# Projecting the second half of the value columns inside the first attention steps of a two-block transformer kernel

### Which function is being tuned?

```python
def diff_split(dq):
    q, k, v = jnp.split(dq, (DIFF_QK, 2 * DIFF_QK), axis=-1)
    ...
def diff_attention(q, k_all, v_all, lam):
    s = jnp.einsum('bhmqd,bhmkd->bhmqk', q, k_all).astype(jnp.float32) * ATTN_SCALE
    pr = jax.nn.softmax(s, axis=-1)
    a = pr[:, :, 0] - lam * pr[:, :, 1]
    return jnp.einsum('bhqk,bhke->bhqe', a.astype(v_all.dtype), v_all)

def diff_mixer(dq, dq_c, p, lam_init, cos, sin, need_ctx):
    q, k, v = diff_split(dq)
    q_c, k_c, v_c = diff_split(dq_c)
    q, k = apply_rope(q, cos, sin), apply_rope(k, cos, sin)
    ...
    k_all = jnp.concatenate([k_c, k], axis=3)
    v_all = jnp.concatenate([v_c, v], axis=2)
    ...
# dq = (h @ p['w_in'])[..., RWKV_COLS:], dq_c the same of the context
```

### Which lines change?

The last two pieces of `diff_projection`, columns 256 to 511 of the values, leave it. They are made in `diff_attention` as six token tiles: tile 0 ahead of the first scores, and tile u+1 in step u, between the scores and the turning. They alternate between banks 6 and 7. VectorE copies tile u-1 to the values at the end of its step u, and a tile from the third on waits for the copy of the tile two before it. The first value product of head 0 waits for all six copies. The rotations are spread otherwise over the remaining pieces, the projection becomes a soft phase, and TensorE waits for its other engines after tile 0.

```diff
-    halves = [("q", b) for b in range(4)] + [("k", b) for b in range(4)] + [("v", c, t) for c in range(2) for t in range(2)]
+    halves = [("q", b) for b in range(4)] + [("k", b) for b in range(4)] + [("v", 0, t) for t in range(2)]
...
-    turned_at = {4: (0,), 5: (1,), 6: (2,), 7: (3,), 8: (4, 5), 9: (6,), 10: (7,)}
+    turned_at = {4: (0,), 5: (1, 2), 6: (3,), 7: (4,), 8: (5, 6), 9: (7,)}
+    k.diff = {"t0": t0, "read": read, "rotated": turned, "roped": roped}
...
-    return Phase("diff_projection", sync=sync, tensor=tensor, vector=vector, scalar=scalar)
+    ph = Phase("diff_projection", sync=sync, tensor=tensor, vector=vector, scalar=scalar)
+    ph.soft = True
+    return ph
...
     def values(pe, h, keys):
+        if h == 0 and 0 in keys:
+            pe.wait_ge(late_read, 10 + TT)
         if 0 in keys:
...
+    A, C = view(M, A_A, KD, S), k.ctxT
+    late_read, late_done, roped = (k.diff[x] for x in ("read", "rotated", "roped"))
+    late_bank = lambda t: k.bank[6 + t % 2][:, 0:256]
+
+    def late_values(k, pe, t):
+        if t == 0:
+            pe.wait_ge(roped, 7)
+            k.late_tile = k.pe_stream.take(KD, 256)
+        elif t == 1:
+            pe.wait_ge(roped, 8)
+        else:
+            pe.wait_ge(late_read, 10 + t - 1)
+        src, c = (C, t * P) if t < 2 else (A, (t - 2) * P)
+        mm = block_token(pe, late_bank(t), lambda q: src[:, q, c:c + P], k.late_tile, KD)
+        mm.then_inc(late_done, 1) if t < TT - 1 else mm.then_inc(k.half_done, 2)
+
     def tensor(k, pe):
+        late_values(k, pe, 0)
+        settle(k, pe, "diff_projection")
         for u in range(N + 2):
...
                 scores(pe, u, 1)
+            if u < TT - 1:
+                late_values(k, pe, u + 1)
             if h >= 0 and step < 3:
...
                 dve.scalar_tensor_tensor(out=pr[:, 0, :], in0=pr[:, 1, :], scalar=r, in1=pr[:, 0, :],
                                          op0=ALU.mult, op1=ALU.subtract).then_inc(ready, 1)
+                if u <= TT:
+                    dve.wait_ge(*((late_done, 8 + u) if u < TT else (k.half_done, 2 * (k.diff["t0"] + 6))))
+                    ins = dve.tensor_copy(V[:, u - 1, 256:512], late_bank(u - 1))
+                    ins.then_inc(late_read, 1)
                 if i == 3:
```

### What does the profiler show before the change?

One profiled execution on the slowest core, in us unless ns is written; L12 is line 12 of the kernel. 1 busy time (PEld: TensorE's weight loads), 2 busy tenths in 40 slices (PEclk: granted clock), 3 DMA queues, 4 the chain that ended last, 5 costly groups with the idle time before them and its releaser, 6 DMA issues.

```text
span 2597.8 us, 45302 instructions
## 1 busy us (share of the span) xinstructions
PE 2469.0 (95%) x19512; PEld 1922.4 (74%) x19512; DVE 1340.1 (52%) x2575; ACT 516.9 (20%) x1040; POOL 127.6 (5%) x106
## 2 busy tenths in 40 slices
PE   8979999999999999999998999999888899999998
PEld 5945888888686547888885564557888846888887
DVE  5534655533544426555433246466666536777633
ACT  2122001000102421010001014223434222122101
POOL 0000000000000000000000000002322200000000
PEclk9988999999999999999999989999999999999999
DMA  5324223234222013332334200300000033222132
GB/s 169 122 81 130 78 85 98 74 82 119 67 66 66 1 61 103 97 98 72 83 89 144 72 33 1 103 17 3 4 4 4 4 98 122 73 98 97 50 86 77
DMA packets 222174, 190.27 MB, mean 73 GB/s; under 512 B 8712, under 2 KB 220073, under 8 KB 221977
## 3 DMA queue, kind: packets, MB, share of 16 engines
q1 hardware_dynamic: 221682, 187.29, 23.2%
q10 hardware_dynamic: 294, 0.09, 0.0%
HBM read 185.25 MB, written 2.10 MB: 72 GB/s over the span
## 4 chain that ended last, share of the span: by engine, by line
PE 88%; DVE 5%; issue 1%; ACT 1%; SPq 1%; DMA 1%; POOL 1%; POOLq 0%; DVEq 0%; ACTq 0%
PE psum L1631 31%; PE psum L1852 14%; PE psum L512 8%; PE psum L2712 6%; PE psum L1129 4%; PE psum L1343 3%; PE psum L1340 3%; PE psum L3267 2%; PE psum L543 2%; PE psum L1065 1%; PE psum L2263 1%; PE psum L2719 1%; PE psum L534 1%; PE psum L2281 1%; PE psum L1108 1%
## 5 line engine op out<-in xcount | busy, mean ns | idle before, releaser
L1631 PE MATMUL psum<-sbuf 128*128 128x256 f32 x3696 | 804.1, 381 | 3.8 <-DMA sbuf<-in_w_up_dram 1.9
L1631 PEld LDWEIGHTS psum<-sbuf 128*128 128x128 f32 x3696 | 707.1, 191 | 100.3 <-issue 2.4
L1852 PE MATMUL psum<-sbuf 128*128 128x256 f32 x1716 | 370.9, 379 | 0.0
L1852 PEld LDWEIGHTS psum<-sbuf 128*128 128x128 f32 x1716 | 326.6, 190 | 43.8
L1715 DVE TENSOR_TENSOR sbuf<-sbuf,psum 128x256 f32<-128x256 f32 x462 | 177.8, 417 | 200.2 <-PE psum L1631 198.9
L512 PE MATMUL psum<-sbuf 128*128 128x512 f32 (+3 forms) x688 | 245.6, 514 | 0.3 <-issue 0.3
L2712 PE MATMUL psum<-sbuf 64*64 64x64 f32 (+1 forms) x5952 | 211.8, 225 | 31.0 <-DVE sbuf L3104 10.2
L2712 PEld LDWEIGHTS psum<-sbuf 64*64 64x64 f32 x5952 | 196.3, 137 | 44.0 <-issue 23.4
L512 PEld LDWEIGHTS psum<-sbuf 128*128 128x128 f32 (+2 forms) x688 | 127.9, 187 | 109.2 <-issue 102.2
L1888 DVE TENSOR_TENSOR sbuf<-sbuf,psum 128x256 f32<-128x256 f32 x84 | 34.1, 419 | 217.2 <-PE psum L1852 216.8
L427 POOL TENSOR_TENSOR sbuf<-sbuf 128x512 f32<-128x512 f32 x30 | 37.8, 1278 | 1898.4 <-DVE sbuf L413 1898.2
(11 more groups left out here) (286 smaller groups left out, 2763.0 us busy)
## 6 DMA issues: line engine op xcount, KB each, us to landing
sbuf<-in_w_mod_dram SPq DMA_DIRECT2D x24, 1024.0 KB, 5.1
sbuf<-in_w_ffn_gate_dram SPq DMA_DIRECT2D x22, 1024.0 KB, 5.5
sbuf<-in_w_ffn_up_dram SPq DMA_DIRECT2D x22, 1024.0 KB, 7.7
sbuf<-in_w_ffn_down_dram SPq DMA_DIRECT2D x32, 704.0 KB, 5.6
sbuf<-in_w_up_dram SPq DMA_DIRECT2D x22, 1024.0 KB, 7.1
sbuf<-in_w_out_dram SPq DMA_DIRECT2D x12, 1024.0 KB, 7.7
sbuf<-in_w_in_dram SPq DMA_DIRECT2D x12, 1024.0 KB, 5.5
sbuf<-in_w_down_dram SPq DMA_DIRECT2D x16, 704.0 KB, 5.9
```

The costliest lines, as they stand in the source:

```text
L1631: mm = pe.matmul(bank, w[:, q, :], rhs[:, q, :], start=q == 0, stop=q == 3)
L1852: mm = pe.matmul(bank_of(g, p), wt[:, q, :], rhs_of[p][:, q, :], start=q == 0, stop=q == UNITS - 1)
```

### How fast was the old version?

| What | Value |
| --- | --- |
| median of 3 runs | 2602.45 us (2601.07 to 2602.95) |
| the profiled execution, its own time | 2599.62 us |
| its span | 2597.8 us |
| TensorE busy (matmul) | 2469.0 us, 95% of the span |
| VectorE busy | 1340.1 us, 52% |
| ScalarE busy | 516.9 us, 20% |
| chain that ended last, PE share | 88% |
| mean granted TensorE clock | 0.979 |

### Faster or slower?

Slower: a run takes 0.72% more time than it did.

The changed kernel took 2620.86 us (median of 4 runs, 2617.99 to 2623.84) against 2602.06 us before (4 runs, 2601.07 to 2602.95): a ratio of 1.0072, interval 1.0055 to 1.009, or 18.8 us longer. The execution profiled after the change took 2623.84 us, the slowest of its four, with a span of 2622.0 us and a mean granted clock of 0.975 against 0.979 (the granted clock is the share of TensorE's full clock that it got, here as a mean). TensorE executed 19512 matmul instructions both times, busy for 2476.1 us (before 2469.0); VectorE was busy for 1340.1 us both times. So hardly any work was added; time was.

A forecast was written before the change was run, and what follows sets the result against it. TensorE was taken to bound the projection, and exchanges between TensorE, VectorE and ScalarE the attention steps. A loss of 5.3 us at full clock plus 7 us for low clock made 12 us: 2614 us, range 2604 to 2625.

The forecast's parts named there:

- the first scores would come 18.4 us earlier: Start of the attention: with 96 matmul instructions out of the projection, first scores start at 1511.9 instead of 1530.26.
- the tile in step u waits for a copy: Attention steps: tile u+1 waits for VectorE's copy of tile u-1, starting 5.9 us into step u, about 4.2 idle.
- The sum at the full clock: First scores to step 7: 57.3 us, so step 7 starts at 1569.2 instead of 1563.91, 5.3 us lost.
- The term that was mis-sized: Attention steps: gaps of 4.2 us lower the granted clock; two tiles at half clock, 3.5 us each, cost 7 us more.
- The way to faster that was named: Attention steps: early copies, TensorE never waits, steps cost 5.1 to 5.9 us, about 15 us gained, 2587 us; faster 0.10.

### Why was the prediction right, and where it was off?

The main cause of the 18.8 us is the place of one short copy. In each of steps 1 to 4, TensorE waited for a bank that VectorE emptied only at the end of its own step: 16.0 us of idle TensorE for four copies of 0.42 us, with 3.0 us more in step 6. In these five steps the granted clock was 0.68 to 0.85. With nothing but the copy moved to the front of VectorE's step, the same change made the kernel faster than before, 2592.24 us or a ratio of 0.9955.

The account, in us, goes by four traces. From the first score to step 7 it is 33.65 before, 67.18 in the changed kernel, 57.73 in one with filler matmuls, whose output nothing uses, in the gaps of steps 1 to 4, and 39.91 in one with the copy first. The last two still hold some low clock. With the gaps filled, the value product and the turning of step 6 take 4.26 us, against 2.57 before; without these 1.69 it would be 56.04. With the copy first, steps 5 and 6 take 12.21, against 8.99 before; without these 3.22 it would be 36.69. Both are estimates from these rows.

| Part | How it is worked out | us |
| --- | --- | --- |
| first scores earlier | from the rotation after the tenth piece: 1530.26 - 1506.33 = 23.93 before, 1513.88 - 1508.97 = 4.91 after; less 0.86 for the rotation that moved ahead of this mark | -18.2 |
| the tiles' work in steps without the wait, clock full | 36.69 - 33.65 | +3.0 |
| the wait for the copy, clock full | 56.04 - 36.69 | +19.4 |
| the low clock up to step 7 | 67.18 - 56.04 | +11.1 |
| the low clock from step 7 on | 63.74 - 60.49 | +3.3 |
| sum | | +18.6 |

That the sum is so near to the 18.8 us between the medians is in part luck. The two traced executions differ by 24.2 us in span; 1.8 of the rest lie ahead of this stretch and 3.8 behind it, where the three traced kernels with the tiles do the same work and yet differ among themselves by up to 2.1 and 3.2 us. The work of the five tiles in the steps, some 3.65 us each, costs so little because these steps had 4.55 us of idle TensorE and a clock of 0.75 before the change, where steps 0 to 4 with the copy first ran without a gap at 1.00.

Point by point:

- That the first scores would come 18.4 us earlier held: 18.2 us.
- That the tile in step u waits for a copy standing behind both maxima and the combination held. It was forecast to start 5.9 us into the step, with 4.2 us idle; it started at 5.55, with 4.0 idle. The copy itself was rightly 0.4 us (0.42); the handover was 0.05 us instead of 0.2, and scores to first maximum 1.59 instead of 1.7.
- The sum at the full clock, 57.3 us from the first score to step 7, was 1.3 us too high: the kernel with filler matmuls took 57.73 us, 56.04 without the low clock in its step 6.
- The term that was mis-sized is the clock. It was put at 7 us, two tiles' worth; it cost 11.1 us up to step 7. All four waiting tiles were slow (6.30, 5.41, 6.57 and 5.35 us instead of 3.72), and the value product of step 6 took 3.78 us instead of 1.98. A further 3.3 us were lost after step 7, which the prediction had left at its old speed. The predicted 2614 us is 6.9 below the 2620.86 measured; the clock makes 7.4, and the sum at the full clock takes 1.3 off.
- The way to faster that was named, copies early enough that TensorE never waits, was put at 15 us gained; the kernel with the copy first gained about 12 us (0.45%). Its clock fell in steps 5 and 6 (0.72), after the tiles, and again in step 10.

The Trainium skill, TensorE: Matmul & The Clock Gate, section "HAM oscillation — how this bites in real kernels", describes a loop in which each gap sends TensorE back to its low clock, so that every turn of the loop pays again. The trace agrees: with a gap in each of four steps, each of the four tiles after a gap was slow, and with the gaps filled all four read 3.72 us.

That all of the low clock goes back to the waits for the copy is not shown. The 3.3 us after step 7 are lost in step 10, which takes 8.26 us at a clock of 0.59; with the copy first, where TensorE waits for no copy, the same step takes 8.29 us at 0.59, and with the gaps filled 5.04 us at 1.00, as before the change. With the copy first another 3.2 us are lost in steps 5 and 6 (clock 0.72). So losses of this kind need no wait for the copy. Why the clock falls there in some of these kernels and not in others stays open, and no run tried to keep it up. Giving the tiles four half-bank buffers instead of two banks was not tried, since TensorE would write one half of a bank while VectorE reads the other: the Trainium skill, PSUM — Partial Sum Buffer, section "PSUM bank collisions raise a hardware error", says two engines must not be in one bank and the same 32 partitions at the same time; no run here shows it. How much of the wait of steps 1 to 4 and of step 6 each brings by itself was not separated by a run either.

### What carries over to other kernels?

When work is moved into the steps of a pipeline, look at where the instruction that frees its buffer stands in the order of its engine: a copy of 0.42 us made TensorE wait 4.0 us in each of four steps because it stood last, and not at all once it stood first. Price a gap in TensorE twice, as the wait itself and as the slower matmuls behind it: here some 19 us, and the 9.5 us up to step 7 that came back when the gaps were filled. When a wait is suspected of costing clock, useless matmuls in the gap tell the two apart: they leave the wait and give back the clock.

### What did the hardware show that was not expected?

More matmuls took less time: four further tiles of work, which filled 14.6 us of idle time (four gaps fell from 3.98 to 0.34 us), brought the ratio from 1.0072 to 1.0012. And the length of a single gap did not decide the clock. In the kernel with the copy first, TensorE was idle for 1.50 us in step 5, and soon behind that a score matmul took 1.03 us where it takes 0.59 us at the full clock; in the kernel with filler matmuls the same step had an idle time of 1.57 us and the scores behind it stayed at 0.59 us. The timeline of TensorE there, first with the copy first, then with the filler:

```profile
1544.02 1.12 PE L2266 MATMUL psum<-sbuf 64*128 64x512 f32 x2 [1.50 <-ACT sbuf L2371]
...
1545.55 1.03 PE L2266 MATMUL psum<-sbuf 64*128 64x512 f32 x1
```

```profile
1562.40 1.12 PE L2266 MATMUL psum<-sbuf 64*128 64x512 f32 x2 [1.57 <-ACT sbuf L2374]
...
1563.93 0.59 PE L2266 MATMUL psum<-sbuf 64*128 64x512 f32 x1
```
